# First attention layer of a two-block transformer: probability times value with the value as the stationary operand, and the division by the row sum moved ahead of the transposes

**Trace summary.** One profiled execution on the slowest core, in us unless ns is written; L12 is line 12 of the kernel. 1 busy time (PEld: TensorE's weight loads), 2 busy tenths in 40 slices (PEclk: granted clock), 3 DMA queues, 4 the chain that ended last, 5 costly groups with the idle time before them and its releaser, 6 DMA issues. The chain is left out here.

```text
span 906.0 us, 14857 instructions
## 1 busy us (share of the span) xinstructions
PE 888.7 (98%) x4796; PEld 743.3 (82%) x4796; DVE 645.3 (71%) x1305; ACT 509.7 (56%) x1017; POOL 124.6 (14%) x168
## 2 busy tenths in 40 slices
PE   8999999999999999999999999999999999999998
PEld 7878787888888888888878888888887778878876
DVE  4768756766666679787467666666876878777785
ACT  6653836445444456686354444444656666666573
POOL 1310300000000000355010000000530401400401
PEclk9999999999999999999999999999999999999999
DMA  9643143656555557101437665555464445454431
GB/s 336 226 150 114 31 157 116 209 191 197 193 188 197 193 186 232 48 25 48 140 116 223 195 189 192 198 185 191 142 221 144 140 140 184 149 179 141 163 116 47
DMA packets 41609, 145.75 MB, mean 161 GB/s; under 512 B 4688, under 2 KB 6224, under 8 KB 41552
## 3 DMA queue, kind: packets, MB, share of 16 engines
q1 hardware_dynamic: 41264, 144.93, 48.2%
q10 hardware_dynamic: 288, 0.07, 0.0%
HBM read 143.93 MB, written 1.05 MB: 160 GB/s over the span
## 5 line engine op out<-in xcount | busy, mean ns | idle before, releaser
L463 DVE TENSOR_TENSOR wl<-raw,wh 128x1024 fp32r<-128x1024 f32 (+2 forms) x270 | 329.3, 1223 | 89.7 <-ACT wh L458 87.0
L458 ACT ACTIVATE wh<-raw 128x1024 fp32r<-128x1024 f32 (+2 forms) x270 | 281.7, 1046 | 66.0 <-PE acc L355 43.3
L353 PE MATMUL acc<-wh,xhl 128*128 128x512 f32 (+1 forms) x472 | 190.8, 404 | 1.3 <-DVE wl L463 0.9
L355 PE MATMUL acc<-wh,xhl 128*128 128x512 f32 (+1 forms) x472 | 184.6, 391 | 0.0
L354 PE MATMUL acc<-wl,xhl 128*128 128x512 f32 (+1 forms) x472 | 184.0, 390 | 0.0
L353 PEld LDWEIGHTS acc<-wh,xhl 128*128 128x128 f32 x472 | 88.7, 188 | 25.8 <-issue 8.0
L355 PEld LDWEIGHTS acc<-wh,xhl 128*128 128x128 f32 x472 | 88.6, 188 | 19.1
L354 PEld LDWEIGHTS acc<-wl,xhl 128*128 128x128 f32 x472 | 88.9, 188 | 16.3
L353 PE MATMUL acc<-wh,hh 128*128 128x512 f32 x256 | 100.2, 392 | 0.0
L354 PE MATMUL acc<-wl,hh 128*128 128x512 f32 x256 | 100.0, 391 | 0.0
L355 PE MATMUL acc<-wh,hl 128*128 128x512 f32 x256 | 99.7, 390 | 0.0
(11 more groups left out here) (302 smaller groups left out, 1350.5 us busy)
## 6 DMA issues: line engine op xcount, KB each, us to landing
raw<-stream SPq DMA_DIRECT2D x266, 512.0 KB, 3.4
raw<-stream SPq DMA_DIRECT2D x4, 352.0 KB, 6.5
h<-x SPq DMA_DIRECT2D x4, 256.0 KB, 4.0
out<-h SPq DMA_DIRECT2D x3, 256.0 KB, 2.1
row<-rows SPq DMA_DIRECT2D x1, 700.0 KB, 9.4
probs<-sel SPq DMA_DIRECT2D x1, 512.0 KB, 8.3
cst<-consts SPq DMA_DIRECT2D x1, 507.0 KB, 7.6
out<-h SPq DMA_DIRECT2D x2, 128.0 KB, 2.0
```

The costliest lines, as they stand in the source:

```text
L353: nc.tensor.matmul(out_, ah, bh, start=start, stop=False, skip_group_check=True)
L355: return nc.tensor.matmul(out_, al, bh, start=False, stop=stop_, skip_group_check=True)
L458: nc.scalar.activation(used(u, wh[:, u % SPLIT, :]), used(u, raw[:, u % RAW, :]), ACT.Copy).then_inc(w_hi, 1)
L463: nc.vector.tensor_tensor(used(u, wl[:, u % SPLIT, :]), used(u, raw[:, u % RAW, :]), used(u, wh[:, u % SPLIT, :]).bitcast(F32), ALU.subtra ...
```

**Starting point.**

- time of the runs, us: 907.37 median of 3 (907.10 to 908.17)
- profiled execution, span from the first to the last instruction, us: 906.0
- PE busy: 888.7 us (98%)
- PE loading weights: 743.3 us (82%)
- DVE busy: 645.3 us (71%)
- ACT busy: 509.7 us (56%)
- POOL busy: 124.6 us (14%)
- granted clock of PE, mean: 1.000

**Reference program.**

```
scores = q @ k.T (+ forget-gate bias for B; top-64 selection for A) + causal mask
probs  = exp(scores - max) / sum(exp(scores - max))
o      = probs @ v                     # 128 queries x 64
h      = h + concat(o over 16 heads) @ w_out
```

**Patch.**

- `turn_p` puts head 1 into a bank of its own (`turned_bank`: `acc[2]`), so both heads are turned one after the other without a copy between them. It waits for `p_normed` in place of the exponentials, and for both copies of the step before.
- VectorE divides the probabilities ahead of the transposes (`reciprocals`): a reciprocal of the four row sums, a wait for it, and four `tensor_scalar` in place on `probs`, each with a scalar per partition from `rs`. GpSimd's `coefficients` for this layer are gone.
- `o_mix` replaces `mix`: v is stationary (128 keys x 64 channels), the turned probabilities move (256 columns for the first 128 keys, 128 for the second). Head 0 writes partitions 0 to 63 of the output, head 1 partitions 64 to 127, that is, each uses one half of the array's columns. The result has the channels on the partitions.
- So `ab_scaled`, the four blocks of `pe_turn_block` on `o_tok`, and their copies are gone. `o_to_high` (ScalarE) and `o_to_low` (VectorE) write one block of xh and xl per step straight from PSUM (`ab_out`: `misc` or `acc[3]`), 128 x 256 each.
- The last iteration of the steps is moved into the projection: behind its first unit come the transposes of step 7 and the mix of step 6, behind the second the mix of step 7. The blocks and semaphore counts of later stages get names (`B_M0` and so on); their work is the same.

```diff
@@ pe_group
-                pe.wait_ge(w_lo if block_b is None else w_hi, u + 1)
+                pe.wait_ge(w_hi if steps or block_b is not None else w_lo, u + 1)
...
+                    if steps:
+                        pe.wait_ge(o_high, 2 * uu + 2)
...
+                            if steps:
+                                pe.wait_ge(o_low, 2 * uu + 2)
@@ banks
+        def turned_bank(st, a):
+            return acc[2] if st < STEPS_AB and a == 1 else ptp
+        def ab_out(st):
+            return (misc, acc[3])[st % 2][:, 0:SEQ]
@@ TensorE
             def turn_p(st, a):
-                pe.wait_ge(s_exped, 2 * st + a + 1)
-                pe.wait_ge(s_copied, 2 * st + a)
+                if st < STEPS_AB:
+                    pe.wait_ge(p_normed, 2 * st + a + 1)
+                    pe.wait_ge(s_copied, 2 * st)
...
+            def o_mix(st):
+                pe.wait_ge(s_copied, 2 * st + 2)
+                if st >= 2:
+                    pe.wait_ge(o_low, st - 1)
+                v = ab_values(st)
+                for s in range(2):
+                    for a in range(2):
+                        last = mm(ab_out(st)[a * HD:(a + 1) * HD, s * P:SEQ], v(a)(s),
+                                  c_pt(st, a)[:, 2 * s * P:SEQ + s * P], start=s == 0, stop=s == 1,
+                                  skip_group_check=True)
+                        if s == 1:
+                            last.then_inc(o_mixed, 1)
...
             def ab_iter(it):
                 if 0 <= it - DEEP < STEPS_AB:
                     turn_p(it - DEEP, 0)
+                    turn_p(it - DEEP, 1)
                 if it < STEPS_AB:
                     ab_scores(it)
-                if it >= STEPS_AB:
-                    mix(it - DEEP - 1, ab_values(it - DEEP - 1))
-                if 0 <= it - DEEP < STEPS_AB:
-                    turn_p(it - DEEP, 1)
-                if DEEP < it < STEPS_AB:
...
-                    mix(it - DEEP - 1, ab_values(it - DEEP - 1))
+                if it > DEEP:
+                    o_mix(it - DEEP - 1)
...
-            for it in range(2, STEPS_AB + DEEP):
+            for it in range(2, STEPS_AB + DEEP - 1):
                 ab_iter(it)
-                if it in (STEPS_AB, STEPS_AB + 1):
-                    pe_turn_block(pe, 1, o_tok, (it - STEPS_AB,))
...
             def ab_output(uu):
                 if uu == 0:
-                    mix(STEPS_AB - 1, ab_values(STEPS_AB - 1))
-                    pe_turn_block(pe, 1, o_tok, (2,))
+                    ab_iter(STEPS_AB + DEEP - 1)
                 if uu == 1:
-                    pe.wait_ge(s_scaled, STEPS_AB)
-                    pe_turn_block(pe, 1, o_tok, (3,))
-            output_and_turn(G_ABO, U_ABO, 1, 0, ab_output)
+                    o_mix(STEPS_AB - 1)
+            output_and_turn(G_ABO, U_ABO, None, 0, ab_output, B_M0, scores_read)
@@ ScalarE
+            def o_to_high(st):
+                act.wait_ge(o_mixed, 2 * st + 2)
+                s_.activation(xh[:, st, :], ab_out(st), ACT.Copy).then_inc(o_high, 1)
...
             for it in range(1, STEPS_AB + DEEP):
                 if 0 <= it - DEEP < STEPS_AB:
                     p_first(it - DEEP)
+                if it - DEEP >= 2:
+                    o_to_high(it - DEEP - 2)
                 if it - 1 < STEPS_AB:
                     exponentials(it - 1)
@@ GpSimd
-            for it in range(STEPS_AB):
-                coefficients(it).then_inc(s_coef, 1)
@@ VectorE
+            def reciprocals(st):
+                dve.wait_ge(s_exped, 2 * st + 2)
+                v_.reciprocal(c_stat(rs, st), c_stat(su, st)).then_inc(p_recip, 1)
+                dve.wait_ge(p_recip, st + 1)
+                for a in range(2):
+                    for t, _, n in TK:
+                        c0 = t * 2 * P + a * n
+                        last = v_.tensor_scalar(probs[:, st % DEEP, c0:c0 + n], probs[:, st % DEEP, c0:c0 + n],
+                                                c_stat(rs, st)[:, a, t:t + 1], None, ALU.mult)
+                    last.then_inc(p_normed, 1)
+            def o_to_low(st):
+                dve.wait_ge(o_high, st + 1)
+                v_.tensor_tensor(xl[:, st, :], ab_out(st), xh[:, st, :].bitcast(F32), ALU.subtract).then_inc(o_low, 1)
             for it in range(STEPS_AB + DEEP):
+                if 0 <= it - 2 < STEPS_AB:
+                    reciprocals(it - 2)
                 if 0 <= it - DEEP < STEPS_AB:
                     p_second(it - DEEP)
-                if it < STEPS_AB - 1:
+                if it < STEPS_AB:
                     ab_peaks(it)
-                if it > DEEP:
-                    ab_scaled(it - DEEP - 1)
-                if it == STEPS_AB - 1:
-                    ab_peaks(it)
+                if it - DEEP >= 2:
+                    o_to_low(it - DEEP - 2)
                 if 0 <= it - (STEPS_AB - 2) < LEAD:
                     split(U_ABO + it - (STEPS_AB - 2))
-                if it in (STEPS_AB, STEPS_AB + 1):
-                    dve_turn_block(dve, 1, ccs=(it - STEPS_AB,))
```

More of the change, by code:

```diff
@@ L355, in mm3, with pe_group @@
             return nc.tensor.matmul(out_, al, bh, start=False, stop=stop_, skip_group_check=True)
-        def pe_group(pe, g, u0, n, w, k0=0, block_b=None, free=None, after=None, ready=None, close=True, late=False):
+        def pe_group(pe, g, u0, n, w, k0=0, block_b=None, free=None, after=None, ready=None, close=True, late=False, steps=False):
             for uu in range(n):
                 u = u0 + uu
-                pe.wait_ge(w_lo if block_b is None else w_hi, u + 1)
+                pe.wait_ge(w_hi if steps or block_b is not None else w_lo, u + 1)
                 if ready is not None:
@@ L368, in pe_group @@
                     pe.wait_ge(ev_dve, left(g - 1))
-                if block_b is not None:
-                    pe.wait_ge(hi_out, 4 * block_b + uu + 1)
+                if steps or block_b is not None:
+                    if steps:
+                        pe.wait_ge(o_high, 2 * uu + 2)
+                    else:
+                        pe.wait_ge(hi_out, 4 * block_b + uu + 1)
                     for part, (x, w_) in enumerate(((xh, wh), (xh, wl), (xl, wh))):
@@ L788, in keep_clock, with output_and_turn @@
                     mm(bank[:, :], zero[:, 0:P], zero[:, :], start=True, stop=True, skip_group_check=True)
-            def output_and_turn(g, u0, b, h0, behind):
-                pe_group(pe, g, u0, 4, GW, block_b=b, after=behind)
+            def output_and_turn(g, u0, b, h0, behind, next_b, ready=None):
+                pe_group(pe, g, u0, 4, GW, block_b=b, after=behind, ready=ready, steps=b is None)
                 def turn(uu):
@@ L1120, in turn_compress @@
                     last.then_inc(pe_prep, 1)
-            pe_group(pe, G_C, U_C, 4, CQ, block_b=3, after=lambda uu: turn_rest(3, H_AB, uu), late=True)
+            pe_group(pe, G_C, U_C, 4, CQ, block_b=B_A1, after=lambda uu: turn_rest(B_A1, H_AB, uu), late=True)
             pe_group(pe, G_C + 1, U_CQ, 4, GW, after=turn_compress)
@@ L1403, in free @@
                             pe.wait_ge(h_done, H_F + 4 * (s - 2) + 2 * j + 2)
-                    pe_group(pe, j, l_unit(s) + 4 * j, 4, GW, free=free, block_b=6 if s == 0 and j == 0 else None,
+                    pe_group(pe, j, l_unit(s) + 4 * j, 4, GW, free=free, block_b=B_F if s == 0 and j == 0 else None,
                              after=lambda uu, j=j: behind(s, 4 * j + uu))
@@ L1633, in _, with last_steps @@
             act.sem_inc(z_act, 2)
-            output_and_turn(U_ABO, 2, G_MLP0)
-            mlp(0, U_M0, N_M0, 3, G_ATTN1)
+            def last_steps(uu):
+                if uu < 2:
+                    o_to_high(STEPS_AB - 2 + uu)
+            output_and_turn(U_ABO, B_M0, G_MLP0, last_steps)
+            mlp(0, U_M0, N_M0, B_A1, G_ATTN1)
             act.wait_ge(h_done, H_M0)
@@ L2040, in scaled, with output_and_turn @@
                                  ALU.mult).then_inc(s_scaled, 1)
-            def output_and_turn(g, u0, b, gain, last_scaled):
-                split(u0 + LEAD)
-                last_scaled()
-                for uu in (1, 2):
+            def output_and_turn(g, u0, b, gain, behind):
+                for uu in range(4):
                     split(u0 + uu + LEAD)
-                    dve_turn_block(dve, b - 1, ccs=(uu + 1,))
-                split(u0 + 3 + LEAD)
+                    behind(uu)
                 residual_group(g, u0, 4, 0, ahead=False)
@@ L2397, in _ @@
                 if it in (STEPS_C, STEPS_C + 1):
-                    dve_turn_block(dve, 4, ccs=(it - STEPS_C,))
+                    dve_turn_block(dve, B_CO, ccs=(it - STEPS_C,))
                 if it in (4, 6):
```

99 lines of the change are left out of this document (60 added, 39 removed).

**Effect.** Change in run time: +0.21%.

The changed kernel takes **909.75 us** (median of 20 runs, 908.26 to 912.91), the kernel before 907.9 in runs made beside it: ratio 1.0021, 95% interval [1.0013, 1.0029]. The forecast was 908.0 in a range of 905.9 to 910.9, with bounds of 907.0 to 909.3 for its own mechanism. The profiled execution took 909.29 us with a span of 907.5; its mean granted clock was 0.998, where the kernel before had 1.000.

What follows compares the result with a forecast made beforehand. TensorE was taken to bound the kernel, with VectorE becoming the bound of the attention steps after the change. Projection entry +0.14 and work between its units +0.50 gave +0.64 us, median 908.0, range 905.9 to 910.9.

Steps and rivals of the forecast that it cites:

- the slow rivals: Column halves taking turns (910.0), scaling at one column a cycle (910.1), a falling clock (910.8); together chance 0.26.
- VectorE becomes the bound: Attention steps: reciprocal and four scalings add 1.19 us a step against 0.7 us of air on VectorE.
- Rival 2: VectorE's scaling at one column a cycle: four cost 1.28 us in place of 0.98, sum +2.7, 910.1; chance 0.08.
- rival 3: VectorE's scalar costs nothing inside SBUF: four scalings 0.72 us, sum -1.2, 906.2; chance 0.10.
- The mix: TensorE's mix per step falls from 1.28 to 0.87 us: 0.66 of work, 0.1 for array shape on either side.
- Rival 1: TensorE's column halves take turns in the mix: 1.52 us each, three on the path, sum +2.6, 910.0; chance 0.15.
- The entry: Start of the projection's first unit on TensorE, set by VectorE's queue: 117.04 against 116.90 us, +0.14 us.
- Between the units: Projection's four units: six transposes and two mixes (2.50 us) replace one mix and two blocks (2.00), +0.50 us.
- The sum at full clock: Whole kernel: entry +0.14 and work between the projection's units +0.50, together +0.64 us, median 908.0.
- A wait put at nothing: TensorE's wait in `o_mix` for `o_low` is met one step earlier; the forecast gave it no cost.
- rival 5: TensorE's clock falls as it idles before the projection: one unit at half rate +2.8, sum +3.4, 910.8; chance 0.03.
- TensorE lost 4.7 us of work: Shorter mixes 3.3 us and dropped transposes 1.4 us; forecast to turn into TensorE's waiting for VectorE.

**Why the prediction was right, and what was off.**

The median lies within the range but 1.75 us above the predicted 908.0, and outside the 907.0 to 909.3 that the forecast gave for its own mechanism. The range holds it only because it was drawn wide enough for the slow rivals, and two of these (column halves in turn, slow scalings) did not happen: that it counts as inside is in part luck. At full clock the kernel takes 907.9 to 908.1 (seven runs with two filled waits; eleven with three), which is the forecast; the rest is the clock, given 3 in 100. Step by step:

- **VectorE becomes the bound**: right. It works without a wait from 93.82 to 114.44, 20.6 us where the sum had 21.1. Of the 0.5, 7 x 0.06 = 0.4 is the four scalings, 0.92 us and not 0.98. Their lengths, 283 and 346 ns, are the 0.28 and 0.35 forecast. Rival 2 (1.28) and rival 3 (0.72) are both out. The formula of the Trainium skill (VectorE: DVE Perf Modes, The TRN2 errata) gives 0.64 for four, an estimate. The row of 0.92 decides against it here.
- **The mix**: 0.80 us, forecast 0.87. Rival 1 (halves in turn, 1.52) is refuted by the head left out. Both runs on the mix left its length alone, so the row halves of the scores were the right model for the column halves, and 0.80 - 0.66 = 0.14 us is left in the mix for the changes of shape, not 0.2. Another 0.1 us stands ahead of it: the three transposes before a mix take 0.42 us (120.99 to 121.41), the three before those 0.33. The sum had that part twice, in its 0.43 for transposes and in the 0.2 of the mix.
- **The entry**: forecast +0.14. The transposes start at 114.67; at full clock 0.76 and a mix of 0.80 follow, and the unit would start at 116.23, which is 116.51 in the time of before: -0.4. Of the difference of 0.5, cheaper scalings are 0.4 and the cheaper mix is 0.1.
- **Between the units**: forecast +0.50, with 13.73 us from the first unit to the end of the four. The run with three filled waits has 116.05 to 129.84, 13.79.
- **The sum at full clock**: forecast +0.64; by the rows -0.4 + 0.56 = +0.2, by the medians 908.07 - 907.64 = +0.4. No row places the 0.2 between the two.
- **A wait put at nothing**: "The wait of `o_mix` for `o_low` two steps back is met one step earlier." The trace has TensorE idle 0.60 us for it at 111.94. It costs nothing at the entry, since 1.86 us of waiting for VectorE's copy follow, but it adds to the idle time ahead of the fall.
- **The step that failed** is the weight of rival 5, the clock: "In the opening it was busy 1.47 of 3.00 us and its granted clock stayed 1.00". I took one stretch in which nothing fell as a reason against a fall. In the profile the clock did fall, behind 1.64 of 3.50 us busy, almost the same share. The price was near (one unit at half rate, +2.8 forecast; 1.7 in the profile, where the low clock lasted 3.4 us, and up to 4.9 in the runs, 912.91 - 908.0), the chance was not: it happened in 26 of 26 runs. Had I read the long idle time of TensorE that my own sum led to, 1 to 2 us in a step, as a risk to the clock in every execution, rival 5 would have been the forecast.

Where the expected gain went: TensorE lost 4.7 us of work by the forecast. The runs give 3.5 back at full clock (with those two instructions), VectorE's queue takes 3.8, and the clock takes 1.7 more in the typical run.

**What to carry to other kernels.**

Moving work off the full engine pays only up to the air of the one that gets it: divide the new work per step by that air before counting any gain. When the full engine is TensorE and the new bound makes it wait, its clock is part of the price; put zero products into the long waits, and see whether the spread of the runs closes. Here it closed in two kernels (20 runs, none below 0.999), narrowed in one (5 of 12 still fell) and stayed in one (5 of 11). Work without a deadline (here the weight splits) belongs behind the queue's critical part: moving it was worth 2.3 us for an edit of two lines.

**What the hardware showed that I had not expected.**

- Two column halves of TensorE run in parallel in both orders of issue tried: 0.79 us for one head, 0.80 for both, 0.80 with the heads issued one after the other.
- Of two kernels that differ by zero products alone, with VectorE busy the same 19.79 us of 20, one kept its clock in 11 of 11 runs and the other lost it in 26 of 26 (on other chips). Without the division TensorE waits 1.30 us once and 0.5 us or less elsewhere, and kept its clock in five of five runs. The fall came at 95, 112 or 116 us in different runs of nearly the same program, and the low clock lasted 3.3 to 10 us.
- With GpSimd scaling other columns of the same tile (0.75 us for 128, 0.92 for 256), VectorE's scaling of 256 columns takes 462 ns in place of 346, while its 128-column one stays at 286 (283 alone).
